# Where the low halves start in on-chip memory: shifted weight slots and a shifted layer input

## What was changed

The slots of both rings grow by 16 columns (64 bytes), from `UNIT` to `SLOT`. In `w_lo` the unit's columns start further inside the slot by `LO_SHIFT` = 0, 4, 8, 12, 16 or 24 columns, which is 0, 16, 32, 48, 64 or 96 bytes. `hT_hi` gets 8 columns (32 bytes) behind its data, so `hT_lo` and all that follows starts 32 bytes further. The blocks of ones `ones` and `ones_neg` in `const` shrink from 128 columns to one, which the matmuls and the scan read by a step of zero.

```
+SLOT = UNIT + 16
+LO_SHIFT = (0, 4, 8, 12, 16, 24)
+H_SHIFT = 8
...
-for _name, _n in [("ident", P), ("after_neg", P), ("ones_neg", P), ("ones", P),
+for _name, _n in [("ident", P), ("after_neg", P), ("ones_neg", 1), ("ones", 1),
...
-        w_hi, w_lo = sb("w_hi", RING * UNIT, f32r), sb("w_lo", RING * UNIT, f32r)
+        w_hi, w_lo = sb("w_hi", RING * SLOT, f32r), sb("w_lo", RING * SLOT + 16, f32r)
-        hT_hi, hT_lo = sb("hT_hi", KC * TOKENS, f32r), sb("hT_lo", KC * TOKENS, f32r)
+        hT_hi, hT_lo = sb("hT_hi", KC * TOKENS + H_SHIFT, f32r), sb("hT_lo", KC * TOKENS, f32r)
...
-            s = (u % RING) * UNIT
+            s = (u % RING) * SLOT + (LO_SHIFT[u % RING] if t is w_lo else 0)
...
-  matmul(bank(7, tok * P, P), at(SQUARES + tok * P, P), K("ones"), ...)
+  matmul(bank(7, tok * P, P), at(SQUARES + tok * P, P), K("ones").broadcast_to((P, P)), ...)
-  matmul(A(0, s, P, P), K("ones_neg"), nB[:, s * P:(s + 1) * P], ...)
+  matmul(A(0, s, P, P), K("ones_neg").broadcast_to((P, P)), nB[:, s * P:(s + 1) * P], ...)
-  tensor_tensor_scan(MINUS_C, K("ones")[:, 0:1].broadcast_to((P, TOKENS)), LOGF, ...)
+  tensor_tensor_scan(MINUS_C, K("ones").broadcast_to((P, TOKENS)), LOGF, ...)
...
-    put("ones_neg", -np.ones((P, P)))
-    put("ones", np.ones((P, P)))
+    put("ones_neg", -np.ones((P, 1)))
+    put("ones", np.ones((P, 1)))
```

More of the change, by code:

```diff
@@ L501, in sums @@
                 for tok in range(TT):
-                    mm = nc.tensor.matmul(bank(7, tok * P, P), at(SQUARES + tok * P, P), K("ones"), start=tok == 0, stop=True, skip_group_check=True)
+                    mm = nc.tensor.matmul(bank(7, tok * P, P), at(SQUARES + tok * P, P), K("ones").broadcast_to((P, P)), start=tok == 0, stop=True, skip_group_check=True)
                 mm.then_inc(sums_full.sem, 1)
@@ L680, in after @@
                         for s in (2 * b, 2 * b + 1):
-                            nc.tensor.matmul(A(0, s, P, P), K("ones_neg"), nB[:, s * P:(s + 1) * P], start=False, stop=True, skip_group_check=True)
+                            nc.tensor.matmul(A(0, s, P, P), K("ones_neg").broadcast_to((P, P)), nB[:, s * P:(s + 1) * P], start=False, stop=True, skip_group_check=True)
                     nc.tensor.matmul(bank(2), K("after_neg"), nB, start=True, stop=True).then_inc(after_full.sem, 1)
@@ L2070, in fox @@
                 step(nc.vector.scalar_tensor_tensor(LOGF, LOGF, 0.0, LOG1P, ALU.min, ALU.subtract))
-                nc.vector.tensor_tensor_scan(MINUS_C, K("ones")[:, 0:1].broadcast_to((P, TOKENS)), LOGF, 0.0, ALU.mult, ALU.subtract).then_inc(c_ready.sem, 1)
+                nc.vector.tensor_tensor_scan(MINUS_C, K("ones").broadcast_to((P, TOKENS)), LOGF, 0.0, ALU.mult, ALU.subtract).then_inc(c_ready.sem, 1)
                 dve.wait_ge(*c_ready.due(me))
```

## What the kernel has to compute

```
# first block, twice: x += 0.5*swiglu(norm(x)); x += mixer(norm(x)); x += 0.5*swiglu(norm(x));
#                     x += sigmoid(norm(x) @ w_gate) * (p @ w_proj)
#   mixer: stick-breaking attention (layer 0), multiscale pooling (layer 1)
# second block, twice: x += norm(mixer(norm(x))); x += norm(squared_relu_mlp(norm(x)))
#   mixer: compressed / selected / windowed attention (layer 0), forgetting attention (layer 1)
def swiglu(h, w_gu, w_down):            # 1024 -> 2 x 2816 -> 1024
    gate, up = jnp.split(h @ w_gu, 2, axis=-1)
    return (jax.nn.silu(gate) * up) @ w_down
def squared_relu_mlp(h, w_up, w_down):  # 1024 -> 4096 -> 1024
    return jnp.square(jax.nn.relu(h @ w_up)) @ w_down
```

## Baseline

| | |
|---|---|
| median of three executions | 1667.28 us (1666.3, 1667.28, 1668.62) |
| the profiled execution, first to last instruction (span) | 1666.6 us |
| what lies around the span | under 2.1 us: the executions' times less the span are -0.3 to 2.0 us |
| mean granted TensorE clock | 0.997 of full speed |
| TensorE (PE) busy | 1631.1 us, 98% |
| VectorE, ScalarE, GpSimd busy | 1031.5, 810.0, 148.9 us |
| DMA | 282.19 MB, mean 169 GB/s |

### Its profile

One profiled execution on the slowest core, in us unless ns is written; L12 is line 12 of the kernel. 1 busy time (PEld: TensorE's weight loads), 2 busy tenths in 40 slices (PEclk: granted clock), 3 DMA queues, 4 the chain that ended last, 5 costly groups with the idle time before them and its releaser, 6 DMA issues.

```text
span 1666.6 us, 25696 instructions
## 1 busy us (share of the span) xinstructions
PE 1631.1 (98%) x10390; PEld 1444.1 (87%) x10390; DVE 1031.5 (62%) x1060; ACT 810.0 (49%) x999; POOL 148.9 (9%) x117
## 2 busy tenths in 40 slices
PE   8999999999999999999999999988999999999998
PEld 7888887888889888888888998756998999889987
DVE  6454667755457645568454588766755578566554
ACT  6343567544345534456443566344544465454442
POOL 2000123300002100011000131211000000000000
PEclk9999999999999999999999999999999999999999
DMA  8545452364553554555454353412454535335551
GB/s 306 215 161 201 153 190 76 130 252 159 201 199 127 208 203 169 202 200 197 177 195 183 137 204 127 152 51 77 167 188 177 194 134 203 127 127 193 186 179 49
DMA packets 41212, 282.19 MB, mean 169 GB/s; under 512 B 4592, under 2 KB 4720, under 8 KB 7728
## 3 DMA queue, kind: packets, MB, share of 16 engines
q1 hardware_dynamic: 40752, 279.60, 45.6%
q0 software_dynamic: 384, 1.51, 0.2%
HBM read 280.04 MB, written 1.05 MB: 169 GB/s over the span
## 4 chain that ended last, share of the span: by engine, by line
PE 88%; DVE 5%; ACT 3%; issue 1%; POOL 1%; DMA 1%; POOLq 0%; DVEq 0%; SPq 0%; ACTq 0%
PE ps L373 28%; PE ps L376 27%; PE ps L377 27%; DVE w_lo L1722 2%; PE ps L576 1%; ACT arena L1556 1%; POOL arena L2469 1%; ACT arena L1554 0%; DMA raw<-weights 0%; PE ps L679 0%; PE ps L502 0%; DVE stat L2163 0%; ACT arena L1566 0%; DVE X L1882 0%; POOL arena L2492 0%
## 5 line engine op out<-in xcount | busy, mean ns | idle before, releaser
L1722 DVE TENSOR_TENSOR w_lo<-raw,w_hi 128x2048 fp32r<-128x2048 f32 x261 | 594.8, 2298 | 150.3 <-ACT w_hi L1245 150.1
L1245 ACT ACTIVATE w_hi<-raw 128x2048 fp32r<-128x2048 f32 x261 | 491.2, 1907 | 47.7 <-DMA raw<-weights 45.7
L373 PE MATMUL ps<-w_hi,hT_hi 128*128 128x512 f32 (+1 forms) x984 | 384.0, 390 | 10.6 <-DVE hT_lo L1749 7.0
L377 PE MATMUL ps<-w_hi,hT_lo 128*128 128x512 f32 (+1 forms) x984 | 375.2, 381 | 0.0
L376 PE MATMUL ps<-w_lo,hT_hi 128*128 128x512 f32 (+1 forms) x984 | 374.7, 381 | 0.0
L373 PE MATMUL ps<-hT_hi,w_hi 128*128 128x256 f32 x984 | 283.4, 288 | 1.3 <-DVE hT_lo L1749 1.2
L376 PE MATMUL ps<-hT_lo,w_hi 128*128 128x256 f32 x984 | 278.2, 283 | 0.0
L377 PE MATMUL ps<-hT_hi,w_lo 128*128 128x256 f32 x984 | 278.2, 283 | 0.0
L373 PEld LDWEIGHTS ps<-w_hi,hT_hi 128*128 128x128 f32 x984 | 186.2, 189 | 45.4 <-DVE w_lo L1737 7.0
L377 PEld LDWEIGHTS ps<-w_hi,hT_lo 128*128 128x128 f32 x984 | 185.9, 189 | 36.1
L376 PEld LDWEIGHTS ps<-w_lo,hT_hi 128*128 128x128 f32 x984 | 186.5, 190 | 32.0 <-issue 0.7
(11 more groups left out here) (269 smaller groups left out, 1818.2 us busy)
## 6 DMA issues: line engine op xcount, KB each, us to landing
raw<-weights SPq DMA_DIRECT2D x261, 1024.0 KB, 4.8
raw<-weights SPq DMA_DIRECT2D x12, 256.0 KB, 7.1
X<-x SPq DMA_DIRECT2D x4, 256.0 KB, 6.2
out<-X SPq DMA_DIRECT2D x4, 256.0 KB, 2.1
arena<-p POOLq DMA_DIRECT2D x2, 256.0 KB, 5.8
arena<-counts POOLq DMA_DIRECT2D x1, 512.0 KB, 5.0
arena<-nsa_tables POOLq DMA_DIRECT2D x1, 448.0 KB, 6.1
const<-constants SPq DMA_DIRECT2D x1, 427.0 KB, 7.5
```

What stands on the lines that cost most here:

```text
L373: mm = nc.tensor.matmul(dst, a_hi, b_hi, start=start, stop=False, skip_group_check=True)
L377: return nc.tensor.matmul(dst, a_lo, b_hi, start=False, stop=stop, skip_group_check=True)
L1245: nc.scalar.activation(unit_cols(w_hi, u, 0, UNIT), raw[:, r * UNIT:(r + 1) * UNIT], ACT.Copy).then_inc(hi_done.sem, 1)
L1722: nc.vector.tensor_tensor(unit_cols(w_lo, u, 0, UNIT), raw[:, r * UNIT:(r + 1) * UNIT], f(unit_cols(w_hi, u, 0, UNIT)), ALU.subtract).then ...
```

## Timing with the edit

Change in run time: +0.43%.

The changed kernel takes 1674.84 us (median of three, 1674.61 to 1675.11) against 1667.28 before: ratio 1.0043, 95% interval 1.0029 to 1.0056. That is 7.6 us more, slower by 0.45%. The forecast was 1669.0, the rival on the slower side 1676.6.

The account below looks back on a forecast made before the run. The prediction took TensorE, busy 98% of the span, as the bound: number of matmuls times their pace. Its terms, +7.1 - 6.9 + 1.5 + 0 + 0 = +1.7 us, took 1667.3 to 1669.0 us, range 1655 to 1682.

Parts of the forecast that it names:

- gain and price: Main case: 256-column streams gain, 512-column streams pay, nearly cancelling; +1.7 us in all, chance 0.36.
- The reading of the bound: Opening step: TensorE is busy 98% of the span, other engines have slack, so addresses show only in matmul pace.
- (a): Term for 888 triples streaming 512 columns beside `hT`: +7.1 us, bounds 0 and +14.7.
- (b): Term for 984 triples streaming 256 columns of `hT`: -6.9 us, bounds 0 and -8.6.
- its own rule: Basis of the sum: starts alike mod 64 settle at 120 ns (256 columns) and 227 ns (512 columns).
- (c): Term for 744 triples streaming 256 columns of `hid`: +1.5 us, bounds -0.6 and +5.9.
- (d): Term for 264 triples streaming 512 columns beside `hid`: taken as 0, bounds -4.4 and +4.4 us.
- (e): The rest: 256 weight columns, sums with step zero, constants' DMA, shifted writes; taken as 0.
- A pair is a streamed operand and the load beside it: Head of the part-by-part sum: pairs' distances, counted from sizes mod 64, set the paces; total +1.7 us.
- a period longer than 64 bytes: Failure sign closing the prediction: if it matters, the slots' 64-byte step, counted as nothing, would act.
- slower rival: Loading `hT_lo` at 32 costs 512-column streams in every slot: +9.3 us, 1676.6; chance 0.24.
- faster rival: Shifts leave 512-column streams beside `hT` at 227 ns: -11.3 us, 1656.0; chance 0.28.

Follow-up runs that it names:

- e3: Kernel before with only the slots' step grown by 64 bytes in both rings, blocks of ones shrunk, no shifts: +2.0 us.
- e4: Kernel before with `hid_lo` moved to be alike modulo 64, 128 bytes past level: 512 columns beside `hid` 231.4 ns, 256 columns 117.9 ns.
- e8: Kernel before with `hid_lo` moved to be level modulo 256: 512 columns beside `hid` 227.7 ns, 256 columns 120.0 ns.
- e11: The changed kernel without the 64 bytes a slot, all bases level modulo 256, `hid` as before the change: +7.2 us against before.
- e12: Kernel before with both weight halves, `hT` and `hid` all 32 bytes further, distances kept: 1667.41 us, ratio 0.9997.
- e7: Kernel before with only slot 5's `w_lo` 32 bytes further: 512 columns beside `hT` average 231.9 ns there, 227.0 to 228.5 in slots 0 to 4.
- e5: Kernel before with both halves of `hT` 192 bytes past level in all stages: 2.8 us faster.
- e9: Kernel before with places of `hT` and `hid` chosen stage by stage, weight slots unmoved: 7.2 us under before.

## Afterwards

### Why the prediction came out as it did

The time lies 5.8 us above the forecast and inside its range; "slower" had a chance of 0.32. The long form did lose and the short form did gain, as forecast; gain and price did not cancel. The reading of the bound was right: the addresses moved nothing but TensorE's pace, and no wait, conversion or transfer took part. The terms:

- **(a), long form of `hT`:** predicted +7.1, measured +10.1 by the paces (+9.3 from start to start). Slots 0 and 4 were priced at 5.5 ns and cost 5.7 and 6.0, +4.8 us against +4.6. Slots 1 and 3 were priced at 2.75 by a bare middle and cost 2.5 and 2.2, +2.1 against +2.5. Slots 2 and 5 were priced at nothing and cost 3.7 and 3.0: +3.2 us.
- **(b), short form of `hT`:** predicted -6.9, measured -3.6 by the paces (-4.4 from start to start). Slots 0, 2, 4 and 5 gained 1.4 to 1.8 ns where 2.0 to 2.9 were taken, slot 3 half a nanosecond, slot 1 nothing. By the paces this is the largest miss. The prediction did not keep to its own rule here: in slots 2 and 5 both pairs are alike modulo 64, so the rule gives them nothing and (b) -5.2; the -2.0 ns that it took for them all the same came close to the 1.8 and 1.7 measured, without a reason that the runs bear out.
- **(c), short form of `hid`:** predicted +1.5, measured +2.4, of which 1.9 in slot 4 alone, whose units run at 119.8 ns.
- **(d):** 0 against -0.6. **(e):** the step of zero costs 1 ns on 48 matmuls; the smaller DMA and the shifted writes give and cost nothing, as said. The 96 triples of 256 weight columns beside `hT` gave -0.5.

The step that failed is the one at the head of the sum: "A pair is a streamed operand and the load beside it", with distances counted "from the sizes mod 64". From it came the nothing for slots 2 and 5 in (a) and the full 2.9 ns for slots 0 and 4 in (b). The runs put two things in its place. Being alike modulo 64 is not enough (e3 and e4: 230.7 and 231.4 ns where all is alike modulo 64; e8: 227.7 once alike modulo 256). And the distances of the pairs do not fix the pace, whatever the period (e11's slot 2: 231.6 ns with both pairs level; e3's slot 0: 233.3 and 228.8 ns with the same addresses). The prediction named the first as what could make it wrong, "a period longer than 64 bytes"; it is real, but the slots' step, by which it was to act, is not what made the change slow: e11 drops the step, levels the bases and is just as slow.

The slower rival came within 2 us and its test was met (slots 1, 2, 3 and 5 average 230.7 ns, over its 229.3), but its mechanism is wrong: a load at 32 costs nothing by itself (e12), and a stream at 32 beside a level load costs nearly as much (e7). The faster rival falls with (a). Runs with the same instructions in the four kinds lie between 1660.6 and 1677.4. The rule of the Trainium skill that PE never waits on anyone ("SBUF — State Buffer", section "SBUF: two separate sides"), read as the prediction read it, so that no address matters, would give 1667.3 for all of them; the measurement decides. Whether TensorE waits here for its own weight load or for something else, no run shows.

What stays open is the law: which arrangement of four places gives which pace. Over the kernel before and all thirteen variants, whole units without a late start have the long form at 226.6 to 228.9 ns where all four are alike modulo 256 (466 units), and at 228.8 to 233.8 everywhere else (585 units). Where they are not alike, places alone do not fix it (e3's slot 0), nor do they fix the short form. Two units of e5, both in slot 4 and 48 starts each:

```profile
1381.16 0.28 PE L373 MATMUL ps<-hT_hi,w_hi 128*128 128x256 f32 x1
...
1386.60 0.28 PE L373 MATMUL ps<-w_hi,hT_hi 128*128 128x256 f32 x1
...
1508.91 0.28 PE L373 MATMUL ps<-hT_hi,w_hi 128*128 128x256 f32 x1
...
1514.56 0.39 PE L373 MATMUL ps<-w_hi,hid_hi 128*128 128x512 f32 x1
```

5.44 / 48 = 113.3 and 5.65 / 48 = 117.7 ns with the same places. The first follows a unit of the short form, the second one of the long form: what ran before counts too, and no run took this apart. It may lie behind e9's 117.7 against e3's 114.4 and behind e11's slot 2 as well, where the layout need not be the cause. What inside the chip makes it so was not seen; that the stream and the load meet in one memory is argued, not shown.

### What to carry to other kernels

Where a kernel lives on matmuls with a fresh load each, the place of its operands is a knob of 1%, and a change that pads a tensor moves every tensor behind it: compute all places modulo 256 before and after, and compare paces from starts, kind by kind and unit by unit. Here the two stream lengths want opposite layouts (512 columns level, 256 columns apart), so a change that treats all alike gives back what it gains; choosing the place by stage took 7.2 us off. A price read from one existing arrangement held well for that arrangement (5.5 against 5.7 and 6.0 ns), and a price of zero for arrangements that no row shows did not.

### What was not expected of the hardware

- The pace depends on places modulo 256 bytes: for the same instructions, whole units without a late start run at 226.6 to 233.8 ns with 512 columns, and at 113.3 to 120.1 ns with 256.
- It depends on more than places: with the same addresses and instructions, units of e3 stand at 233.3 and at 228.8 ns.
- Level operands are the best layout for 512 columns (226.7 ns) and among the worst for 256 (120.0).
- One odd operand of the four is enough for nearly the full price: `w_lo` at 32 in one slot gives 232.1 ns there, 226.7 in the slot before it.
- Moving all of them by 32 bytes changes no pace by 0.05 ns.
